# Two transformer blocks on eight cores: second attention reordered, four modulation slots, first down output in another bank

### What is the reference?

```python
def reference(...):
    x = first_block(x, meta_tokens, ...)    # 256 tokens + 16 meta tokens, width 1024
    return second_block(x, c_2, ...)

# first_block: windowed attention and forgetting attention side by side, output product, then
gu = hn @ w_gate_up                          # 1024 -> 2 x 2816
ff = (silu(gu[..., :D_FF]) * gu[..., D_FF:]) @ w_down
h = h + rms_norm(ff, ln_post_ffn)

# second_block
mod = silu(c) @ w_ada + b_ada                # 6 x 1024 values: shift, scale and gate, twice
h = modulate(rmsnorm(x), sh_a, sc_a)
qa, ka, va, q_lat, kv_lat, k_rope_raw = split(h @ w_in)
o_a = windowed_gqa(qa, ka, va, sink)         # 8 query heads, 2 key heads of 64
o_b = latent_attention(q_lat, kv_lat, k_rope_raw, ...)   # 8 heads, latent of 128 for keys and values
mixed = concatenate([rmsnorm(o_a, g1), rmsnorm(o_b, g2)])
x = x + g_a * (mixed @ w_out)
x = x + g_f * peer(modulate(rmsnorm(x), sh_f, sc_f), ...)  # 128 picked experts a token
return rmsnorm(x, final_norm)
```

### Which lines change?

It edits seven things.

- `ada_slots` becomes four slots of 128 x 1024, two of them at the end of SBUF. Loads j = 2 and 3 wait for nothing, load j waits for `ada_used` j - 3, and POOL requests seven instead of five ahead of its wait for the first attention.
- VectorE reduces twice in feed-forward steps j with j % 5 in (1, 3) and never in the last two.
- Down outputs are moved on by one bank, and the first waits for FC - 1 activations.
- TensorE: the warming matmul and the fold into bank 3 go, the fold of chunks 4 and 5 goes to bank 6, value transposes come first, value products stand in two places among the query work, absorbed queries come after scores 0 and 1, and scores 2 and 3 surround the attends of 0 and 1.
- TensorE: turn 3 comes after the first four output chunks, and the last four output chunks stand together, followed by `sum_half(1)`.
- ScalarE and VectorE follow: the small value copy directly after wide_q, the large one ahead of the first exps; q_abs after `own_divide(1)`; `take_attended` split in two, its first part ahead of `own_divide(2)`.
- `own_exps(3)` comes after the take of turn 2.

```diff
-        ada_slots = put("ada_slots", [P, 2, D])
+        ada_slots = put("ada_slots", [P, ADA_SLOTS // 2, D])
...
+        more_ada_slots = put("more_ada_slots", [P, ADA_SLOTS // 2, D], end - ADA_SLOTS // 2 * D)
...
+        def out_bank(r):
+
+            return bank[(r + (R_DOWN <= r < R_KV2)) % 4]
...
             def fetch_modulation(j):
-                pool.wait_ge(s["ada_used"], j - 1)
-                pool.dma_start(ada_slots[:, j % 2, :], w_ada[j]).then_inc(ada_landed[j % 2], 16)
+                if j >= ADA_SLOTS:
+                    pool.wait_ge(s["ada_used"], j - ADA_SLOTS + 1)
+                pool.dma_start(ada_slot(j), w_ada[j]).then_inc(ada_landed[j % ADA_SLOTS], 16)
...
-                if j == ADA_EARLY + 2:
+                if j == ADA_EARLY + ADA_SLOTS:
                     pool.wait_ge(s["mixed_set"], len(units))
...
             act.wait_ge(s["q_tiles_used"], DC - N_Q2)
             nc.scalar.activation(wide_q[:, 0:512], bank[4][:, :], ACT.Copy).then_inc(s["wide_q_set"], 1)
-            act.wait_ge(s["q_folded"], 1)
-            square(squares[:, 1, 0:QR_C * OWN], bank[2][:, 4 * OWN:6 * OWN])
+            act.wait_ge(s["v2_turned"], 1)
+            nc.scalar.activation(v2_nat[:, :, 0:P], ...).then_inc(s["v2_set"], 1)
+            act.wait_ge(s["latent_set"], 2)
+            square(squares[:, 1, 0:QR_C * OWN], bank[6][:, 4 * OWN:6 * OWN])
+            act.wait_ge(s["q_folded"], 2)
             nc.scalar.activation(own_q[:, :, :], ...).then_inc(s["own_q_set"], 1)
             factors((own_rstd, bank[6][:, N2:N2 + OWN], OWN, QR_C * P))
+            act.wait_ge(s["values_made"], 1)
+            nc.scalar.activation(v2_nat[:, :, P:P + HEADS * DH], ...).then_inc(s["values_set"], 1)
...
             own_take_probs_t(0)
             own_take_probs_t(1)
-            own_exps(2)
-            own_exps(3)
...
-            own_take_probs_t(2)
-            own_take_probs_t(3)
...
+            own_exps(2)
             square_attended(0)
+            own_take_probs_t(2)
+            own_exps(3)
+            own_take_probs_t(3)
...
-            pe.wait_ge(s["ffn_act_set"], FC)
+            pe.wait_ge(s["ffn_act_set"], FC - 1)
...
-            stay_warm(bank[3], 1)
...
+            for t in range(2):
+                ins = nc.tensor.transpose(bank[3][:, t * P:(t + 1) * P], kv2[:, KV_V, ...], ident[:, :])
+            ins.then_inc(s["v2_turned"], 1)
+            pe.wait_ge(s["wide_q_set"], 2)
+            fold(bank[6], wide_q, (4, 5)).then_inc(s["q_folded"], 1)
+            fold(bank[5], wide_q, range(4)).then_inc(s["q_folded"], 1)
+            make_values(0)
+
+            pe.wait_ge(s["rstd_set"], 6)
+            sum_squares(bank[6][:, N2:N2 + OWN], ...)
+            pe.wait_ge(s["own_q_set"], 1)
+            nc.tensor.matmul(bank[5][:, N2:N2 + 4 * OWN], cst2("rot64"), own_q, ...)
...
+            pe.wait_ge(s["v2_set"], 1)
+            make_values(1)
             pe.wait_ge(s["rope_set"], 2)
             pe.wait_ge(s["rstd_set"], 7)
             own_scores(0)
             own_scores(1)
...
             own_turn_probs(0)
             own_turn_probs(1)
+            pe.wait_ge(s["q_abs_set"], 1)
+            pe.wait_ge(s["rope_set"], 3)
+            own_scores(2)
             own_attend(0)
             own_attend(1)
+            own_scores(3)
             own_turn_probs(2)
-            own_turn_probs(3)
...
             for c in range(4):
                 own_layer(T_OUT2 + c, c, mixed2, [bank[2], bank[3]], D, alone=True)
+            own_turn_probs(3)
             sum_half(0)
             own_attend(2)
             own_attend(3)
             pe.wait_ge(s["own_normed_set"], 2)
             for c in range(4, DC):
                 own_layer(T_OUT2 + c, c, mixed2, [bank[5], bank[6]], D, alone=True)
-                if c == 5:
-                    pe.wait_ge(s["rstd_set"], 8)
-                    sum_half(1)
+            pe.wait_ge(s["rstd_set"], 8)
+            sum_half(1)
...
-                modulation(2 if j % 4 == 3 else 1)
+                if j < FC - 2:
+                    modulation(2 if j % 5 in (1, 3) else 1)
```

More of the change, by code:

```diff
@@ L329, in build @@
         assert top[0] <= end
+        more_ada_slots = put("more_ada_slots", [P, ADA_SLOTS // 2, D], end - ADA_SLOTS // 2 * D)
+        assert top[0] <= end - ADA_SLOTS // 2 * D
         late = put("late", [P, N_LATE, D], ffn_at)
@@ L982, in bank_free @@
                     pe.wait_ge(s["products_taken"], r - 3)
-                return bank[r % 4]
+                return out_bank(r)
             def split_tile(t):
@@ L1264, in own_scores, with make_values @@
                 ins.then_inc(s["own_scores_done"], 1)
+            def make_values(t):
+                ins = nc.tensor.matmul(bank[2 + t][:, :], v2_kv[:, t * P:(t + 1) * P], weights_of("v_up"), start=True, stop=True)
+                if t:
+                    ins.then_inc(s["values_made"], 1)
+            pe.wait_ge(s["proj_evacuated"], R_KV2 + KV_V + 1 - N_QK1)
+            for t in range(2):
+                ins = nc.tensor.transpose(bank[3][:, t * P:(t + 1) * P], kv2[:, KV_V, t * P:(t + 1) * P], ident[:, :])
+            ins.then_inc(s["v2_turned"], 1)
[4 more added lines that the diff above has]
+            pe.wait_ge(s["rstd_set"], 6)
+            sum_squares(bank[6][:, N2:N2 + OWN], [squares[:, 1, c * OWN:(c + 1) * OWN] for c in range(QR_C)])
+            pe.wait_ge(s["own_q_set"], 1)
+            nc.tensor.matmul(bank[5][:, N2:N2 + 4 * OWN], cst2("rot64"), own_q[:, :, :].rearrange("p c n -> p (c n)"),
+                             start=True, stop=True).then_inc(s["rot_done"], 1)
+            w_rope = weights_of("q_rope").rearrange("p (c a n) -> p c a n", c=QR_C, a=2)
+            for a in range(2):
+                for c in range(QR_C):
+                    ins = nc.tensor.matmul(bank[7][:, a * OWN:(a + 1) * OWN], w_rope[:, c, a, :], v2_q[:, c, :], start=(c == 0), stop=(c == QR_C - 1))
+            ins.then_inc(s["q_rope_made"], 1)
+            pe.wait_ge(s["v2_set"], 1)
+            make_values(1)
             pe.wait_ge(s["rope_set"], 2)
@@ L1272, in _ @@
                              start=True, stop=True).then_inc(s["rot_done"], 1)
[L1273 to L1285, removed]
+            pe.wait_ge(s["k_rope_set"], 1)
+            for h in range(HEADS):
+                for c in range(QR_C):
+                    ins = nc.tensor.matmul(bank[0][:, h * OWN:(h + 1) * OWN], up_keys[:, h, c, :], v2_q[:, c, :], start=(c == 0), stop=(c == QR_C - 1))
+            ins.then_inc(s["q_abs_made"], 1)
             def own_turn_probs(u):
@@ L1778, in _, with take_attended, sum_attended @@
             own_divide(1)
+            dve.wait_ge(s["q_abs_made"], 1)
+            nc.vector.scalar_tensor_tensor(out=q_abs[:, :, :], in0=bank[0][:, 0:N2].rearrange("p (h n) -> p h n", n=OWN), scalar=float(QK) ** -0.5,
+                                           in1=over_chunks(own_rstd, HEADS), op0=ALU.mult, op1=ALU.mult).then_inc(s["q_abs_set"], 1)
             own_max(2)
+            def take_attended(half):
+                chunks = slice(4 * half, 4 * half + 4)
+                dve.wait_ge(s["own_attended"], 2 * half + 2)
+                nc.vector.tensor_tensor(mixed2[:, chunks, :], attended_bank[half][:, 0:P].rearrange("p (c n) -> p c n", n=OWN),
+                                        over_tokens(vcols("out_norm")[:, chunks], 4), ALU.mult).then_inc(s["own_normed_set"], 1)
+            def sum_attended(half):
+                dve.wait_ge(s["squared"], 15 + half)
+                half_sum = own_sum[:, half * P:(half + 1) * P].rearrange("p (g n) -> p g n", n=OWN)
+                step(nc.vector.tensor_reduce(half_sum[:, 0, :], own_sq[:, 4 * half:4 * half + 4, :].rearrange("p c n -> p n c"), AX_X, ALU.add))
+                settle()
+                nc.vector.tensor_copy(half_sum[:, 1:GROUPS, :], half_sum[:, 0:1, :].broadcast_to([P, GROUPS - 1, OWN])).then_inc(s["own_squared"], 1)
+            take_attended(0)
+            own_divide(2)
             own_max(3)
-            own_divide(2)
             own_divide(3)
+            sum_attended(0)
             def own_squares(src, parts):
```

36 lines of the change are left out of this document (12 added, 24 removed).

### What does the profiler show before the change?

One profiled execution on the slowest core, in us unless ns is written; L12 is line 12 of the kernel. 1 busy time (PEld: TensorE's weight loads), 2 busy tenths in 40 slices (PEclk: granted clock), 3 DMA queues, 4 the chain that ended last, 5 costly groups with the idle time before them and its releaser, 6 DMA issues.

```text
span 553.2 us, 8379 instructions; the slowest of 8 cores (538.9 to 553.2 us)
## 1 busy us (share of the span) xinstructions
PE 468.3 (85%) x3334; PEld 372.9 (67%) x3334; DVE 352.1 (64%) x722; ACT 212.6 (38%) x398; POOL 118.9 (21%) x153
## 2 busy tenths in 40 slices
PE   7999998999989999999999999899998205934445
PEld 3689985779789999999999999788344201100012
DVE  2575588767788778697777676972444787033432
ACT  5543329866544444445445444441322111000010
POOL 2122010000001110111111111600001887586600
PEclk9699999999999999999999999997699555967677
DMA  8888661019519999999999999799270999999980
GB/s 206 290 218 281 189 214 54 2 56 322 201 47 296 309 304 293 315 302 300 294 297 301 294 289 272 226 319 331 88 222 7 284 297 296 314 303 307 334 288 16
DMA packets 36328, 132.40 MB, mean 239 GB/s; under 512 B 4401, under 2 KB 4801, under 8 KB 36034
## 3 DMA queue, kind: packets, MB, share of 16 engines
q0 software_dynamic: 19008, 71.04, 41.2%
q1 hardware_dynamic: 17136, 60.78, 35.4%
q10 hardware_dynamic: 146, 0.06, 0.1%
HBM read 131.71 MB, written 0.15 MB: 238 GB/s over the span
## 4 chain that ended last, share of the span: by engine, by line
PE 53%; DMA 18%; DVE 11%; POOL 8%; issue 5%; ACT 3%; another core or an unknown queue 1%; POOLq 0%; SPq 0%; DVEq 0%; ACTq 0%
PE psum L997 10%; PE psum L999 9%; PE psum L998 9%; DMA ada_slots<-w_ada 9%; DMA v_rows<-down_experts,expert 7%; POOL u_rows L584 5%; POOL v_rows L584 3%; PE psum L1100 2%; PE psum L1194 2%; PE psum L1387 2%; DVE ada_slots L1451 2%; DMA resid<-x_t 2%; DVE ring_low L1420 2%; PE psum L1086 2%; PE psum L1153 1%
## 5 line engine op out<-in xcount | busy, mean ns | idle before, releaser
L997 PE MATMUL psum<-x_high,w_high 128*128 128x256 f32 (+1 forms) x536 | 153.7, 287 | 3.3 <-DVE x_low L1460 3.0
L999 PE MATMUL psum<-x_high,ring_low 128*128 128x256 f32 (+1 forms) x536 | 152.8, 285 | 0.0
L998 PE MATMUL psum<-x_low,w_high 128*128 128x256 f32 (+1 forms) x536 | 152.7, 285 | 0.0
L1420 DVE TENSOR_TENSOR ring_low<-ring,w_high 128x1024 fp32r<-128x1024 f32 x96 | 116.9, 1224 | 25.1 <-ACT w_high L656 25.0
L656 ACT ACTIVATE w_high<-ring 128x1024 fp32r<-128x1024 f32 x96 | 101.1, 1056 | 61.8 <-PE psum L999 41.9
L997 PEld LDWEIGHTS psum<-x_high,w_high 128*128 128x128 f32 x536 | 102.7, 192 | 6.7 <-issue 4.2
L999 PEld LDWEIGHTS psum<-x_high,ring_low 128*128 128x128 f32 x536 | 102.8, 192 | 0.0
L998 PEld LDWEIGHTS psum<-x_low,w_high 128*128 128x128 f32 x536 | 102.2, 191 | 0.1
L1387 PE MATMUL psum<-v_rows,weighted 128*32 128x512 f32 x128 | 50.4, 812 | 59.0 <-DMA v_rows<-down_experts,expert 29.3
L1451 DVE CUSTOM_DVE_ANT_0 ada_slots<-ada_slots,cond 128x1024 f32<-128x1024 f32 x48 | 58.7, 1223 | 33.5 <-DMA ada_slots<-w_ada 33.5
L1387 PEld LDWEIGHTS psum<-v_rows,weighted 128*32 128x32 f32 x128 | 11.1, 135 | 97.9 <-issue 72.7
(11 more groups left out here) (286 smaller groups left out, 611.8 us busy)
## 6 DMA issues: line engine op xcount, KB each, us to landing
ring<-weights SPq DMA_DIRECT2D x110, 512.0 KB, 6.7
ada_slots<-w_ada POOLq DMA_DIRECT2D x48, 512.0 KB, 7.0
late<-weights POOLq DMA_DIRECT2D x12, 512.0 KB, 14.8
ring<-weights_q SPq DMA_DIRECT2D x4, 384.0 KB, 5.7
q_tiles<-weights_q POOLq DMA_DIRECT2D x4, 384.0 KB, 6.1
real_rows<-bias_line POOLq DMA_DIRECT2D x1, 1468.5 KB, 9.6
small_sb<-small POOLq DMA_DIRECT2D x1, 1280.0 KB, 12.5
resid<-x_t SPq DMA_DIRECT2D x2, 544.0 KB, 10.1
```

The lines of the kernel that those rows point to most:

```text
L997: nc.tensor.matmul(b[:, 0:n], cut_cols(high, c), xh, start=(c == 0), stop=False)
L998: nc.tensor.matmul(b[:, 0:n], cut_cols(high, c), xl, start=False, stop=False)
L999: ins = nc.tensor.matmul(b[:, 0:n], cut_cols(low, c), xh, start=False, stop=(c == DC - 1))
L1420: nc.vector.tensor_tensor(ring_low[:, u % RING, :], ring[:, u % RING, :], w_high[:, u % HIGHS, :].bitcast(F32), ALU.subtract).then_inc(s[" ...
```

### What were the times without the change?

| what | value |
|---|---|
| time, median of 3 (lowest, highest) | 556.49 us (552.22, 571.29) |
| time of the profiled execution | 554.98 us |
| its span on the slowest core (7) | 553.2 us |
| spans of cores 0 to 7 | 550.6, 547.4, 548.4, 543.2, 547.9, 538.9, 548.8, 553.2 us |
| mean granted clock of cores 0 to 7 | 0.904, 0.914, 0.916, 0.920, 0.914, 0.913, 0.911, 0.904 |
| busy on core 7 | PE 468.3 us (85%), DVE 352.1, ACT 212.6, POOL 118.9 |
| HBM read | 131.71 MB, 238 GB/s over the span |

### What happened to the run time?

The edit saved 2.9% of the run time.

The changed kernel takes 539.42 us (median; lowest 537.83) against 555.32 for the kernel before in the same comparison: ratio 0.971, 95% interval 0.964 to 0.978. A second comparison on another chip, in experiment 9, gave 0.9735 (0.970 to 0.977). That is faster by more than 2%. The profiled execution, to which the forecast of 544.2 was fitted, took 537.83 us, with spans from 530.8 to 536.0 us; core 7 is still the slowest. In some executions the cores of one die ran at a lower granted clock and took longer, so ratios leave such executions out (the medians above do not), and experiments 1 to 8, run on chips where one die stayed that way, are read on the four other cores.

The account below looks back on a forecast made before the run. TensorE was taken to bind in feed-forward and to be booked but slowed by a low clock in the second attention. 2.2 + 11.6 - 0.5 - 2.5 = 10.8 us off 554.98 gave 544; range 538 to 551.

Parts of the forecast that it names:

- Waits of the front: Feed-forward block and down projection's end: TensorE's waits and the late last sums go, saving 2.2 us, ends 0.5 and 3.
- Two early loads, deeper queues: Near 45 us, two more modulation loads issued beside weight tiles, reduces two deeper: cost 0, ends 0 and 3.5 us.
- The new order at full clock: Second attention: combined output at t = 21.3 us after the q_tiles products end, instead of 32.9, saving 11.6 us.
- The clock: Second attention: one fall near the absorbed queries' end, 3 to 6 us at half clock, costing 2.5, ends 0 and 8.3.
- Query weights late: After the second attention: ring tiles requested as output chunks finish land late, charged 0.5 us, ends 0 and 4.
- Sum: Whole kernel: 2.2 + 11.6 - 0.5 - 2.5 = 10.8 us saved from the profiled 554.98 us, hence 544.
- Rival B: Second attention: the clock never falls, as only idleness counts; 13.3 us saved, 541.7 us; chance 0.24.
- A: Second attention: the clock falls at the folds and stays down; 5.5 us saved, 549.5 us; chance 0.17.
- C: Second attention: output or query tiles late by 4 us and a softmax chain exposed by 2; 550 us; chance 0.13.
- D: Weight stream: four modulation loads compete with it, 23 us lost, 567 us, slower; chance 0.05.

Follow-up runs that it names:

- experiment 9: The changed kernel itself, run again on another chip against the kernel before: 536.81 us, ratio 0.9735 (0.970 to 0.977).
- experiments 1 to 8: Each part of the change alone, or single edits of the changed kernel undone or moved; front alone 570.58 us, attention alone 562.70, kernel before 571.67.
- experiment 4: The changed kernel with two modulation slots instead of four, new calendar and bank kept: front 241.1 to 244.2 us, against 233.6 with four slots on that chip.
- experiment 3: The changed kernel with the second half's sum put back between output chunks 5 and 6: attention 22.3, 23.5 or 25.0 us by low clock.
- experiments 6 and 10: The changed kernel with both value products behind the absorbed queries (attention 26.1 to 27.4 us); with value product 1 in their middle (539.6 us against 536.81).

### Why was the prediction right, and where a size was off?

Point by point, against core 7:

- **Waits of the front: 2.2 us predicted, 3.1 measured.** The mechanism was right: loads late, VectorE late, TensorE late. The listed waits went from 1.8 us to none. The term missed smaller waits of 0.3 and 0.6 us on core 7 that went too; whether they share the cause is not shown. More important, it was worked out for core 7, where it was small: other cores gained up to 7.7 us (core 0: 5.7 us of listed waits, and a low stretch behind one of them worth 1.5). That a wait can also cost the clock stood nowhere in the prediction. Which edit gives it was only partly foreseen: the slots give nearly all (experiment 4), the bank 0.6 us rather than 1.1, and the calendar by itself nothing visible once there are four slots.
- **Two early loads, deeper queues: 0.** Held as far as can be seen: the stage ahead of the front takes 113.3 to 118.6 us before and 113.3 to 116.6 after, and the stretch to wide_q is 23.6 to 23.7 in both.
- **The new order at full clock: t = 21.3.** Levels without low clock are 20.9 us from wide_q, which itself lies 0.24 behind t = 0: t = 21.1. Off by 0.2, and the steps on the way agree too: on core 7 of experiment 9, which did not fall, the absorbed queries start at t = 6.6 and end at 10.1, the output chunks start at 14.3 and 18.3, against 6.4, 9.8, 14.1 and 18.45 foreseen. The sum moved behind the chunks is worth 1.4 as computed (experiment 3).
- **The clock: 2.5 us off for one fall near the end of the absorbed queries.** Place and number were right for core 7 (it fell 10.6 us after wide_q, once), but the size was too large: one such stretch costs 1.2 us (20.9 to 22.1), two together 2.7. It is less than half of 3.4 us: scores 2 take 1.01 us a group at the lower level and 0.57 at the upper (core 7 here and in experiment 9), not twice as long, and a wait of 0.2 us for VectorE ahead of turn 2 goes.
- **Query weights late: 0.5.** Not seen: 18.96 us on six cores. Core 7's 19.6 comes with a clock of 0.5 at 408 us.
- **Sum: 10.8 predicted, 17.2 of span measured on core 7.** 0.9 of the difference lies in the front, 1.4 in the attention; 2.8 and 1.4 lie ahead of the front and in the expert stage, where almost nothing was changed and which vary as much from core to core and run to run. A sum made against one profile of the slowest core inherits that core's bad luck. That the measured time lay inside the range owes something to luck: its lower end had allowed for a calmer last stage. Rival B's time, 541.7, was the nearest, for the wrong reason: the clock did fall, on all eight cores of that profile.
- **Rivals.** A is excluded for the changed kernel: 10.2 us and more of low clock returned only when a value product was moved from its place (experiments 6 and 10). C and D are excluded: TensorE waits for no ring tile and no query weights.

The rule that the prediction cited from the Trainium skill ("TensorE: Matmul & The Clock Gate", section "Part 1: The HAM clock gate"; the lower level belongs to an idle engine) fits the front and not the attention. In the feed-forward block of the kernel before all four falls followed a wait of 2.1 to 3.5 us, as it says. In the second attention the trace disagrees once more: the clock fell at 380.0 us after two us with TensorE booked 1.95. In the 2 us before each of the 75 falls in the second attention, over all profiles, TensorE was booked 1.6 to 2.0 us and its weight loads 1.3 to 2.0: a run of short matmuls with a wait of 0.4 us at most, and no idle stretch.

What stays open: why a given core falls or not in a given run. It differed between cores that do the same work at nearly the same time.

### What carries over to other kernels?

Work that must be done anyway, and can be done at several places, is best put between short matmuls when it is dense: here it hid waits and shortened the time at the lower clock, and the runs suggest that it has to break each long run, not only one. Matmuls on different column strips should be issued together up to the number of strips, and whatever needs the whole array should come after them, even if its result is then a little late. A prefetch of depth two that is consumed by an engine with other duties can cost the engine behind it; judge it on all cores and not on the slowest alone, since a wait there can be followed by a fall of the clock. Settle a theory of the clock only on several runs of all cores.

### What did the runs show that was not expected?

One dense matmul of 0.97 us can decide several microseconds. Moved some 3 us later, it let no core drop to half clock in one profile, and in the next five of eight for 10.2 us (25.5 instead of 21.1 us). Put there in addition, it let none drop in that stage in the one profile taken. And a tighter calendar with too few buffers did worse than the old one: 241.1 to 244.2 us against 236.2 to 237.8.
